# Stick-breaking attention: the product of sigmoid and scan split by heads between VectorE and GpSimd

## The edit

GpSimd multiplies head 1 alone. VectorE, after its two scans and a drain, multiplies head 0. Each signals its own semaphore; TensorE waits for head 0's product before the transposes of head 0 and for head 1's before those of head 1. VectorE's scan waits for head 1's product of two steps before, its own product of head 0 lying before it in program order.

```diff
@@ GpSimd @@
                     pool.wait_ge(S.scanned, done + n + 1)
-                    b = sB[:, n % 3, :, 0:w - 1]
-                    pool.tensor_tensor(b, b, sR[n % 2][:, :, 1:w], ALU.mult).then_inc(S.w_ready, 1)
+                    b = sB[:, n % 3, 1, 0:w - 1]
+                    pool.tensor_tensor(b, b, sR[n % 2][:, 1, 1:w], ALU.mult).then_inc(S.w1_ready, 1)
@@ VectorE, sb_scan(n) @@
                     else:
-                        dve.wait_ge(S.w_ready, SBN * l + n - 1)
+                        dve.wait_ge(S.w1_ready, SBN * l + n - 1)
                     for hf in range(2):
                         o = dve.tensor_tensor_scan(sR[n % 2][:, hf, 0:w][:, ::-1], pair[n % 2][:, hf, 0:w][:, ::-1], no_keys[:, 0:w], 1.0, ALU.mult, ALU.add)
                     o.then_inc(S.scanned, 1)
+                    dve.drain()
+                    b = sB[:, n % 3, 0, 0:w - 1]
+                    dve.tensor_tensor(b, b, sR[n % 2][:, 0, 1:w], ALU.mult).then_inc(S.w0_ready, 1)
@@ TensorE, sb_transpose(n) @@
-                    pe.wait_ge(S.w_ready, SBN * l + n + 1)
                     for hf in range(2):
+                        pe.wait_ge((S.w0_ready, S.w1_ready)[hf], SBN * l + n + 1)
                         for j in range(i + 1):
                             o = pe.transpose(pair[2][:, hf, j * P:(j + 1) * P], sB[:, n % 3, hf, j * P:(j + 1) * P], ident)
```

More of the change, by code:

```diff
@@ L332, in build @@
             nsa_scores nsa_max nsa_exp nsa_scaled nsa_transposed nsa_copied nsa_pv nsa_ohi nsa_ofree
-            sqk_act sqk_dve z_done sig_done scanned w_ready w_turned w_copied spv_done so_lo
+            sqk_act sqk_dve z_done sig_done scanned w0_ready w1_ready w_turned w_copied spv_done so_lo
             gates_set y_set y2_hi y_ready
```

## The program it belongs to

```python
def stick_breaking_attention(q, k, v):
    for i in range(T // SB_QBLOCK):              # blocks of 128 queries
        q0, q1 = i * SB_QBLOCK, (i + 1) * SB_QBLOCK
        z = jnp.einsum('bqhd,bkhd->bhqk', q[:, q0:q1], k[:, :q1]) * scale
        strict = k_pos[None, :] < q_pos[:, None]
        log_1m = jnp.where(strict, -jax.nn.softplus(z), 0.0)
        later = lax.cumsum(log_1m, axis=3, reverse=True) - log_1m
        w = jnp.where(strict, jnp.exp(jax.nn.log_sigmoid(z) + later), 0.0)
        outs.append(jnp.einsum('bhqk,bkhd->bqhd', w.astype(v.dtype), v[:, :q1]))
    return jnp.concatenate(outs, axis=1)
```

## The kernel as it stood

| | |
|---|---|
| median of 3 runs | 2771.89 us (2771.42 to 2772.68) |
| the profiled execution | 2772.48 us, span 2770.7 us |
| TensorE busy | 2721.9 us (98% of the span) |
| VectorE / ScalarE / GpSimd busy | 1212.5 / 1264.1 / 1169.4 us |
| TensorE clock granted | 0.997 of full |
| chain that ended last | TensorE 85%, VectorE 4%, ScalarE 4%, GpSimd 2% |

### Profiler output for the unedited kernel

How to read it: one execution, slowest core, us unless ns; L and a number is a source line. 1 busy time by engine, 2 the same in 40 slices (tenths; PEclk the granted TensorE clock), 3 DMA queues, 4 the chain that set the end, 5 groups by cost and what they waited for, 6 DMA issues and landing times.

```text
span 2770.7 us, 42751 instructions
## 1 busy us (share of the span) xinstructions
PE 2721.9 (98%) x15918; PEld 2277.0 (82%) x15918; DVE 1212.5 (44%) x2066; ACT 1264.1 (46%) x1929; POOL 1169.4 (42%) x470
## 2 busy tenths in 40 slices
PE   7999999999999999999999999999999999999999
PEld 6876888888888776888888889998887678889987
DVE  6275214555123564125553067770315611467731
ACT  5366335555245465345554244442426533444442
POOL 3313553344444215553444544454332235454553
PEclk9999999999999999999999999999999999999999
DMA  6200333333234101342333332322431123323332
GB/s 180 88 13 13 91 107 102 106 91 95 103 111 124 39 13 45 93 133 78 104 91 101 116 95 91 106 95 100 135 101 47 50 61 102 122 92 95 102 107 84
DMA packets 331000, 250.77 MB, mean 91 GB/s; under 512 B 36774, under 2 KB 298614, under 8 KB 330870
## 3 DMA queue, kind: packets, MB, share of 16 engines
q1 hardware_dynamic: 328392, 247.63, 29.4%
q10 hardware_dynamic: 2478, 1.39, 0.2%
HBM read 246.52 MB, written 2.70 MB: 90 GB/s over the span
## 4 chain that ended last, share of the span: by engine, by line
PE 85%; DVE 4%; ACT 4%; issue 3%; DVEq 2%; POOL 2%; ACTq 0%; DMA 0%; SPq 0%; POOLq 0%
PE pair L2058 66%; PE pair L2476 9%; PE pair L2295 2%; PE pair L2333 1%; PE pair L2179 1%; PE pair L2351 1%; DVE wlo L1724 1%; POOL sB L635 1%; PE pair L2168 1%; POOL wlo L603 0%; PE pair L2402 0%; DVE x L1352 0%; ACT whi L1058 0%; ACT tmp L763 0%; PE pair L2419 0%
## 5 line engine op out<-in xcount | busy, mean ns | idle before, releaser
L596 POOL TENSOR_TENSOR wlo<-raw,whi 128x2048 fp32r<-128x2048 f32 x163 | 759.4, 4659 | 966.4 <-ACT whi L712 947.0
L2058 PE MATMUL pair<-hh,whi 128*128 128x512 f32 x1600 | 628.9, 393 | 2.6 <-issue 1.5
L2058 PE MATMUL pair<-hl,whi 128*128 128x512 f32 x1600 | 624.8, 391 | 0.0
L2058 PE MATMUL pair<-hh,wlo 128*128 128x512 f32 x1600 | 624.4, 390 | 0.0
L712 ACT ACTIVATE whi<-raw 128x2048 fp32r<-128x2048 f32 x167 | 319.8, 1915 | 438.6 <-PE pair L2058 426.7
L2058 PEld LDWEIGHTS pair<-hh,whi 128*128 128x128 f32 x1600 | 301.6, 188 | 71.5 <-issue 5.9
L2058 PEld LDWEIGHTS pair<-hh,wlo 128*128 128x128 f32 x1600 | 301.4, 188 | 63.2
L2058 PEld LDWEIGHTS pair<-hl,whi 128*128 128x128 f32 x1600 | 301.6, 189 | 61.3
L603 POOL TENSOR_TENSOR wlo<-raw,whi 128x256 fp32r<-128x256 f32 x128 | 101.2, 826 | 267.6 <-ACT whi L712 144.9
L2476 PE MATMUL pair<-hh,whi 128*128 128x256 f32 x576 | 166.4, 289 | 2.6 <-DVE tmp L1752 2.2
L2476 PE MATMUL pair<-hl,whi 128*128 128x256 f32 x576 | 162.9, 283 | 0.0
(11 more groups left out here) (408 smaller groups left out, 5490.5 us busy)
## 6 DMA issues: line engine op xcount, KB each, us to landing
raw<-in_w_in SPq DMA_DIRECT2D x118, 512.0 KB, 4.0
raw<-in_w_up SPq DMA_DIRECT2D x88, 512.0 KB, 4.5
raw<-in_ffn_w_gate SPq DMA_DIRECT2D x44, 512.0 KB, 4.0
raw<-in_ffn_w_up SPq DMA_DIRECT2D x44, 512.0 KB, 4.6
raw<-in_w_down SPq DMA_DIRECT2D x40, 512.0 KB, 4.0
raw<-in_ffn_w_down SPq DMA_DIRECT2D x40, 512.0 KB, 4.0
raw<-in_w_out SPq DMA_DIRECT2D x24, 512.0 KB, 4.2
raw<-in_w_proj_nsa SPq DMA_DIRECT2D x16, 256.0 KB, 4.0
```

What stands on the lines that cost most here:

```text
L596: pool.tensor_tensor(wlo[:, s, :], raw[:, s, :], whi[:, s, :].bitcast(f32), ALU.subtract).then_inc(lo_ready, 1)
L2058: o = pe.matmul(out, l, r, start=start and first, stop=stop and last)
```

## On the chip

Change in run time: +0.19%.

The changed kernel is slower: the ratio to the kernel before is 1.0019 (95% interval 1.0013 to 1.0026), that is 5.3 us (3.6 to 7.2) on 2772 us. Over 19 executions of each the medians are 2780.0 and 2773.4 us; one slow execution of the kernel before, at 5434 us, has no part in the ratio.

A forecast was written before the change was run, and what follows sets the result against it. The prediction took TensorE to bound the kernel and estimated it later by some 3 us per layer, 6 in both layers. It forecast 2777.8 us, range 2769 to 2784.

The forecast's parts named there:

- TensorE waits 8.0 us in eight places for the product: TensorE stands still for the product in eight steps, 8.0 us in all, the most the change can give back directly there.
- Head 0 comes about 1.7 us after the scans: 512-key step: VectorE's product ends behind GpSimd's, 1.0 + 0.55 + 0.1 = 1.7 us after the scans, 0.4 us sooner.
- The next scans start 1.7 us later: VectorE's own order: its product delays the next scans by 1.7 us; they end at 1.7 + 1.7 = 3.4.
- the product of the step of 384 keys comes at about 4.7 instead of 4.25 us: After scans ending at 3.4, GpSimd's half of 1.54 us and VectorE's product (estimated 0.4) follow; outputs and scans behind shift too.
- 0.5 to 0.6 us per group of four steps: TensorE later by this per group, about twice that in the opening and last groups; some 3 us per layer, 6 in both.
- The other side: Rival: engines do not exclude each other; head 0 at 0.9 us, most of 8.0 us vanishes less 0.2 per group, about 2766 us.
- The largest chance, 0.52: Chances given for the whole kernel's time: faster 0.13, same 0.35, slower 0.52.

## Afterwards

### Why the prediction was right

The main cause: VectorE's product, with both inputs in SBUF, does not run beside GpSimd's product. GpSimd starts 0.01 us ahead, so VectorE's 511 columns take 1.62 us instead of 0.69, and VectorE's next scans stand behind them. With GpSimd made to start after VectorE's product and nothing else altered, it took 0.69 us, the next scans started 0.70 us after the ones before instead of 1.64, and the kernel went from 1.0019 to 0.9979 of the time before. The stretch of stick-breaking steps in the first layer, 53.07 us before and 55.99 in the changed kernel, became 51.31. That swap turns the sign of the change, so the order of the two engines is shown as the cause, and not the work moved to VectorE. The separate waits of TensorE for each head are not it either: with both heads made by GpSimd and only these waits kept, the kernel took 0.9994 (0.9984 to 1.0004) of the time before.

The Trainium skill states this in "SBUF — State Buffer", section "Who interferes with whom": VectorE and GpSimd share a second pair of SBUF ports, an instruction of VectorE with two SBUF inputs contends with a GpSimd instruction that reads SBUF, and the first to issue holds it to its end. The traces agree in both directions: 1.62 instead of 0.69 us for VectorE behind GpSimd, 1.18 instead of 0.73 us for a GpSimd piece of 256 columns that started 0.10 us after VectorE's product.

What was not varied is the order in which TensorE takes the heads. In the changed kernel head 1 is ready 0.54 us before head 0, and TensorE still transposes head 0 first; how much of the loss taking head 1 first would give back is open.

Point by point:

- *TensorE waits 8.0 us in eight places for the product, and no more than that can be given back directly.* The waits became 11.1 us in 16 places: nothing was given back. With GpSimd made to start after VectorE's product they were 1.3 us in the first layer, where the kernel before has 4.0.
- *Head 0 comes about 1.7 us after the scans, 0.4 us sooner than now.* It came 1.71 us after them (scans to 258.99, product to 260.70). TensorE's transposes began 1.86 us after the scans, against 2.2 before: 0.35 us sooner.
- *The next scans start 1.7 us later, and the product of the step of 384 keys comes at about 4.7 instead of 4.25 us.* The scans started 1.64 us after the pair before them, and the product came at 263.77, 4.78 us after 258.99. What was won at one step was lost at the next.
- *0.5 to 0.6 us per group of four steps, about twice that in the opening and the last group, some 3 us per layer.* From the 512-key sigmoid of the third group to that of the fourth (ScalarE, timeline) it was, before and after:

```profile
254.46 1.02 ACT L985 ACTIVATE sB<-pair 128x1024 f32<-128x1024 f32 x1 [1.29 <-PE pair L2368]
...
267.98 1.02 ACT L985 ACTIVATE sB<-pair 128x1024 f32<-128x1024 f32 x1 [1.94 <-PE pair L2368]
```

```profile
254.68 1.02 ACT L985 ACTIVATE sB<-pair 128x1024 f32<-128x1024 f32 x1 [1.30 <-PE pair L2371]
...
268.73 1.02 ACT L985 ACTIVATE sB<-pair 128x1024 f32<-128x1024 f32 x1 [1.94 <-PE pair L2371]
```

  13.52 us became 14.05: 0.53 us more. Up to the first of these sigmoids, which takes in the opening group and the second, the delay is 1.45 us (counted from the layer's first sigmoid of 256 keys, at 230.75 before and 229.52 after, it is 25.16 us instead of 23.71), and from the second of them to the end of the layer's last values it is 0.94. The sum is 2.9 us per layer. The third and the last group came out about as forecast; the shares of the opening and the second did not. At the transposes of the opening group's last step, before and after:

```profile
243.50 1.06 PE L2402 MATMUL pair<-cst,sB 128*128 128x128 f32 x8 [0.61 <-POOL sB L635]
```

```profile
242.86 1.06 PE L2405 MATMUL pair<-cst,sB 128*128 128x128 f32 x8 [0.67 <-DVE sB L1636]
```

  the delay, counted from the same first sigmoid, is 0.59 us, so by this mark the greater part of the 1.45 comes behind it, in the second group. About 1.1 and 0.55 were forecast, which add up to 1.65: that the sum per layer is so close is in part luck.
- *The other side, about 2766 us, if the two engines did not exclude each other.* They do. What the change would then have been worth no run shows as such. With GpSimd's half left out the kernel took 0.9973 of the time before, 7.4 us less, but half of the product is missing there; with all the work done and VectorE going first it took 5.8 us (3.6 to 8.3) less, and the 5.9 of this side lie in that range.

The time: 5.9 us more than before were forecast and 5.3 (3.6 to 7.2) measured. The largest chance, 0.52, was on slower. The prediction does not say from what size on it calls a kernel slower and not the same; the measured 0.19% is small, and its interval (0.13 to 0.26%) is clear of zero.

### What to carry to other kernels

Before work is shared between VectorE and GpSimd, look in the trace for a VectorE instruction of the same kind (two SBUF inputs) that starts just after a GpSimd one: if it is longer by what was left of GpSimd's, halving the work does not halve the time. Then the order is what is left to choose: let the engine whose next work stands on the critical chain go first, and release the other by its signal; here one changed wait was worth 0.4% of the whole kernel. A product put into an engine's program order delays all that stands behind it (here the next scans started 0.70 us after the ones before when it ran alone, and 1.64 us when it was held up), so count the next step too, not only the one that gets its result sooner.

### What the runs showed of the hardware

A blocked VectorE instruction shows in the profile as busy, not as idle: no wait stands in its row, only a duration that is too long. Behind GpSimd's half it ended 0.54 us after GpSimd's end at 511 columns and 0.40 at 383, about 0.15 us less than the 0.69 and 0.56 it takes alone. That fits a fixed part that is over while it waits, with only the streaming of the columns held up; it was not tested further.

The scans, which read the scores from PSUM and a row of zeros from SBUF, were not held up. In the kernel before, a pair of 384 columns took 1.80 us while GpSimd was idle (its next product starts at 238.70), and 1.80 us beside GpSimd's product:

```profile
236.82 1.80 DVE L1632 TENSOR_TENSOR_SCAN sR<-pair,sq 128x384 f32<-128x384 f32 x2 [1.68 <-ACT pair L986]
238.70 1.54 POOL L635 TENSOR_TENSOR sB<-sB,sR 128x766 f32<-128x766 f32 x1 [2.40 <-DVE sR L1632]
...
258.84 2.00 POOL L635 TENSOR_TENSOR sB<-sB,sR 128x1022 f32<-128x1022 f32 x1 [4.51 <-DVE sR L1632]
259.21 1.80 DVE L1632 TENSOR_TENSOR_SCAN sR<-pair,sq 128x384 f32<-128x384 f32 x2 [0.44 <-ACT pair L986]
```
